# The sample token's stage and the output projection as one stage, in units of one output tile

### What does this kernel compute?

```
h = RMSNorm(x);  [q|k|v|g|z|xBC|dt] = h @ w_in
a = silu(g) * DilatedSWA(QKnorm(q), QKnorm(k), v; T5 relative bias)     (16 heads)
s = RMSNormGated(SSD(conv_silu(xBC), dt), z)                             (16 heads)
x_out = x + concat([a, s]) @ w_out
```

### Which lines change?

`Ahead`, `sample` and `finish` become one function, `tail`, without a barrier in it.

- SP loads the state, z, y, o and g first, then the weights in eight slabs of 256 output columns by half of the rows (four slabs of the y half, then four of the attention half), with the keys, x and the values among them. Twelve small loads are issued by ScalarE.
- DVE does the dt chain, the state and the z product before the key scores.
- The projection runs as 16 units of 24 matmuls: output tile `u % 8`, first all eight tiles with the y half, then with the attention half. Each unit sums in one of three banks and is added to x by DVE (`take_out`), so x is added to twice.
- Key scores, softmax and the product with the values stand between the units of the y half; the attention row becomes a column through two small matmuls instead of a store and a load.
- Outputs are stored tile by tile after units 8 to 15.

The diff, cut to its core:

```diff
-            sp.wait_ge(att_ready, 1)
-            sp.dma_start(scr["att_s"], att[:, :]).then_inc(stored, 16)
+            def load_w(n):
+                half, pair = n // PAIRS, n % PAIRS
+                rows = slice(KT, KM) if half == 0 else slice(0, KT)
+                sp.dma_start(w_raw[:, n % WR, :, :], io["w_outT"][:, rows, pair * SLAB:(pair + 1) * SLAB]).then_inc(w_in_[n % WR], 16)
+
+            sp.dma_start(ident[:, :], io["ident"]).then_inc(ident_in, 16)
+            sp.dma_start(st[:, :, :], io["state_s"]).then_inc(state_in, 16)
+            sp.dma_start(zT[:, :, :], tiles(scr["zT"])).then_inc(z_in, 16)
...
+            sp.dma_start(o_tok[:, :, :], scr["o"]).then_inc(o_in, 16)
+            sp.dma_start(gT[:, :, :], tiles(scr["gT"])).then_inc(g_in, 16)
+            load_w(0)
+            load_w(1)
+            for i in range(NP):
+                sp.dma_start(keys[:, i, :], cached(io["cache_k"], i)).then_inc(keys_in, 16)
+            load_w(2)
...
+            load_w(3)
             sp.wait_ge(state_ready, 1)
-            sp.dma_start(io["ssm_s"], st[:, :, :]).then_inc(stored, 16)
-            sp.wait_ge(stored, 32)
+            sp.dma_start(io["ssm_s"], st[:, :, :]).then_inc(state_stored, 16)
+            for n in range(WR, SLABS):
+                sp.wait_ge(done, 2 * (n - WR) + 2)
+                load_w(n)
...
-            act.wait_ge(small_in, 16 * 8)
+            act.dma_start(small[:, 0:1], scr["dtT"][:, C_S:C_S + 1], allow_slow_non_contiguous=True).then_inc(step_in, 16)
+            for i, name in enumerate(("dt_bias", "a_log")):
+                act.dma_start(small[:, 1 + i:2 + i], io[name].rearrange("(h o) -> h o", o=1)).then_inc(step_in, 16)
+            act.dma_start(xs[:, :], scr["xs"]).then_inc(loaded_x, 16)
+            act.dma_start(head_rows[:, :, :], io["head_rows"]).then_inc(heads_in, 16)
+            act.dma_start(cols[:, :], column(scr["q_own"], 0, KT), allow_slow_non_contiguous=True).then_inc(loaded_q, 16)
+
+            def high_w(n):
+                act.wait_ge(w_in_[n % WR], 16 * (n // WR + 1))
+                if n >= 3:
+                    act.wait_ge(done, 2 * n - 4)
+                act.copy(w_hi[:, n % 3, :, :], w_raw[:, n % WR, :, :]).then_inc(w_high, 1)
+
+            act.wait_ge(step_in, 48)
...
+            act.dma_start(near[:, :], io["near"]).then_inc(table_in, 16)
+            act.dma_start(rel[:, :], io["rel_bias"]).then_inc(table_in, 16)
             act.wait_ge(log_ready, 1)
             act.activation(small[:, 7:8], small[:, 6:7], ACTF.Ln).then_inc(logged, 1)
+            act.dma_start(qk[:, 0, :], head_column(scr["q_own"], 0), allow_slow_non_contiguous=True).then_inc(small_in, 16)
+            act.dma_start(qk[:, 1, :], head_column(io["k_own"], OWN), allow_slow_non_contiguous=True).then_inc(small_in, 16)
             act.wait_ge(decay_ready, 1)
             act.activation(factors[:, 1:2], small[:, 9:10], ACTF.Exp).then_inc(factors_ready, 1)
...
+            act.wait_ge(u_ready, 1)
+            act.activation(square[:, :, :], zT[:, :, :], ACTF.Square).then_inc(squared, 1)
+            high_w(0)
+            act.wait_ge(a_ready, 4)
+            act.wait_ge(ones_set, 4)
+            act.copy(mix_hi[:, 0:KT, 0:OWN], mix[:, 0:KT, 0:OWN]).then_inc(high, 1)
+            for part in range(2):
+                act.wait_ge(s_ready, (part + 1) * KT // 2)
+                some = slice(KT + part * KT // 2, KT + (part + 1) * KT // 2)
+                act.copy(mix_hi[:, some, :], mix[:, some, :]).then_inc(high, 1)
+            high_w(1)
+            high_w(2)
+            high_w(3)
             act.wait_ge(top_ready, 1)
...
+            high_w(4)
+            act.wait_ge(a_ready, 5)
+            act.copy(mix_hi[:, 0:KT, OWN:], mix[:, 0:KT, OWN:]).then_inc(high, 1)
+            for n in range(5, SLABS):
+                high_w(n)
...
+            dve.wait_ge(step_in, 48)
             own(dve.tensor_tensor(small[:, 4:5], small[:, 0:1], small[:, 1:2], ALU.add))
...
+            dve.wait_ge(loaded_x, 16)
+            dve.tensor_copy(wide[:, KT:, :], spread(xs[:, KT:], P)).then_inc(widened, 1)
             dve.wait_ge(abs_exp, 1)
             dve.tensor_scalar(small[:, 6:7], small[:, 5:6], 1.0, None, ALU.add).then_inc(log_ready, 1)
+            dve.wait_ge(loaded_q, 16)
+            dve.tensor_copy(wide[:, 0:KT, :], spread(cols[:, 0:KT], P)).then_inc(widened, 1)
...
+            dve.wait_ge(ones_set, 4)
+            column_of_y = y_own[:, :, OWN:OWN + 1].rearrange("p m o -> p (m o)")
+            own(dve.tensor_reduce(column_of_y, outer[:, :, :], axis=AX.X, op=ALU.add))
...
+            dve.tensor_tensor(zT[:, :, :], y_own[:, :, :], zT[:, :, :], ALU.mult).then_inc(u_ready, 1)
...
+            dve.wait_ge(summed, 1)
+            dve.tensor_scalar(means[0:ROWS, 0:COUNT], bank_f[0:ROWS, SUM_AT:SUM_AT + COUNT], EPS, None, ALU.add).then_inc(meaned, 1)
+            low_w(0)
+            dve.wait_ge(root_turned, 1)
+            for m in range(KT):
+                dve.scalar_tensor_tensor(out=mix[:, KT + m, :], in0=zT[:, m, :], scalar=ssd_col[:, m:m + 1], in1=bank_f[:, ROOT_AT:ROOT_AT + N_O],
+                                         op0=ALU.mult, op1=ALU.mult).then_inc(s_ready, 1)
+            low_mix(1, slice(KT, KT + KT // 2), slice(0, N_O))
+            low_mix(2, slice(KT + KT // 2, KM), slice(0, N_O))
+            low_w(1)
+            dve.wait_ge(q_made, 1)
+            score_keys(0)
+            take_out(0)
+            low_w(2)
+            take_out(1)
+            score_keys(1)
+            take_out(2)
+            score_keys(2)
+            take_out(3)
+            low_w(3)
+            dve.wait_ge(small_in, 16 * 4)
+            own(dve.tensor_tensor(prod[:, :], qk[:, 0, :], qk[:, 1, :], ALU.mult))
+            own(dve.tensor_reduce(s0[:, :], prod[:, :], axis=AX.X, op=ALU.add))
+            dve.wait_ge(s_turned, 1)
...
+            dve.tensor_scalar(top[:, 2:3], top[:, 1:2], -1.0, None, ALU.mult).then_inc(top_ready, 1)
+            take_out(4)
+            low_mix(0, A_OWN, slice(0, OWN))
+            take_out(5)
...
+            low_w(4)
             dve.wait_ge(mixed, 1)
...
+            dve.wait_ge(att_turned, 1)
...
+            dve.tensor_tensor(flat(mix[:, 0:KT, OWN:OWN + 1]), bank_f[:, ATT_AT:ATT_AT + KT], flat(gT[:, :, OWN:OWN + 1]), ALU.mult).then_inc(a_ready, 1)
+            low_mix(3, A_OWN, slice(OWN, N_O))
+            take_out(7)
+            for u in range(KT, UNITS):
+                if u % 2 == 0 and u // 2 + 1 < SLABS:
+                    low_w(u // 2 + 1)
+                take_out(u)
...
+            def unit(u):
+                n, m, half = u // 2, u % KT, u // KT
+                pe.wait_ge(w_split, n + 1)
+                if u < 3:
+                    pe.wait_ge(a_ready, 4)
+                else:
+                    pe.wait_ge(added, u - 2)
+                for k in range(KT):
+                    if half == 0 and k % (KT // 2) == 0:
+                        pe.wait_ge(low, k // (KT // 2) + 1)
+                    row = (KT if half == 0 else 0) + k
+                    at = slice(u % 2 * P, (u % 2 + 1) * P)
+                    hi, lo = w_hi[:, n % 3, k, at], w_lo[:, n % WR, k, at]
+                    out = out_banks[u % 3][:, 0:N_O]
+                    pe.matmul(out, hi, mix_hi[:, row, :], start=k == 0, stop=False)
+                    pe.matmul(out, hi, mix_lo[:, row, :], start=False, stop=False)
+                    last = pe.matmul(out, lo, mix_hi[:, row, :], start=False, stop=k == KT - 1)
+                last.then_inc(done, 1)
...
+            pe.wait_ge(widened, 2)
+            pe.wait_ge(a_ready, 4)
+            for m in range(KT):
+                last = pe.matmul(row_q[m // 4][:, m % 4 * P:(m % 4 + 1) * P], wide[:, m, :], ident[:, :], start=True, stop=True)
+            last.then_inc(q_made, 1)
+            pe.wait_ge(rwidened, 1)
...
+            for u in range(4):
+                unit(u)
+            pe.wait_ge(S_ready, NP)
...
+            last.then_inc(s_turned, 1)
+            unit(4)
+            pe.wait_ge(exped, 1)
+            pe.wait_ge(near_out, 1)
...
+            unit(5)
+            pe.wait_ge(back_out, 1)
+            pe.wait_ge(values_in, 16 * NP)
...
+            last.then_inc(mixed, 1)
+            unit(6)
+            unit(7)
+            pe.wait_ge(att_ready, 1)
...
+            last.then_inc(att_turned, 1)
+            pe.wait_ge(low, 4)
+            for u in range(KT, UNITS):
+                unit(u)
...
-            run(sample, ahead)
-            run(finish, ahead)
+        run(tail)
```

More of the change, by code:

```diff
@@ L1604, in _ @@
                     convolve(tile_at[u])
[L1608 to L1633, removed]
@@ L1646, in load @@
         tiles = lambda ap: ap.rearrange("(m p) n -> p m n", p=P)
[L1647 to L1682, removed]
@@ L1685, in sample @@
[L1685 to L1719, removed]
-        rate_exp, abs_ready, abs_exp, log_ready, logged, decay_ready = (
```

(41 more changed lines are left out.)

338 lines of the change are left out of this document (139 added, 199 removed).

### What does the profiler show before the change?

How to read it: one execution, slowest core, us unless ns; L and a number is a source line. 1 busy time by engine, 2 the same in 40 slices (tenths; PEclk the granted TensorE clock), 3 DMA queues, 4 the chain that set the end, 5 groups by cost and what they waited for, 6 DMA issues and landing times. The chain is left out here.

```text
span 1144.4 us, 18076 instructions; the slowest of 8 cores (1128.8 to 1144.4 us)
## 1 busy us (share of the span) xinstructions
PE 958.6 (84%) x7059; PEld 916.9 (80%) x7059; DVE 563.1 (49%) x1168; ACT 381.1 (33%) x633; POOL 164.6 (14%) x193
## 2 busy tenths in 40 slices
PE   2378688899899889699999989899999997834497
PEld 0257688899899889599899989899999997722497
DVE  0696546646554546554453454454534454307443
ACT  0644423313141212423333333333333346201231
POOL 0111000000000000022413232222223222000100
PEclk9989798999999889889999999998999998656589
DMA  8600141230222021222313031203031213019244
GB/s 194 192 1 2 52 99 57 77 94 29 77 70 89 32 77 47 67 100 70 123 35 114 24 119 54 86 32 111 10 108 61 60 61 116 14 16 312 91 133 126
DMA packets 59635, 92.48 MB, mean 81 GB/s; under 512 B 11935, under 2 KB 50767, under 8 KB 56080
## 3 DMA queue, kind: packets, MB, share of 16 engines
q1 hardware_dynamic: 56344, 87.41, 25.2%
q10 hardware_dynamic: 3208, 3.93, 1.2%
HBM read 80.40 MB, written 19.85 MB: 88 GB/s over the span
## 5 line engine op out<-in xcount | busy, mean ns | idle before, releaser
L969 PE MATMUL bank<-p_K_hi,p_w_hi 128*128 128x258 f32 (+5 forms) x592 | 191.5, 324 | 26.6 <-issue 11.7
L969 PE MATMUL bank<-p_w_hi,p_K_hi 128*128 128x256 f32 (+1 forms) x704 | 206.6, 293 | 0.0
L969 PE MATMUL bank<-p_w_hi,p_K_lo 128*128 128x256 f32 (+1 forms) x704 | 200.6, 285 | 0.0
L969 PE MATMUL bank<-p_w_lo,p_K_hi 128*128 128x256 f32 (+1 forms) x704 | 200.5, 285 | 0.0
L969 PE MATMUL bank<-p_K_lo,p_w_hi 128*128 128x258 f32 (+5 forms) x592 | 187.1, 316 | 0.0
L969 PE MATMUL bank<-p_K_hi,p_w_lo 128*128 128x258 f32 (+5 forms) x592 | 186.8, 316 | 0.0
L969 PEld LDWEIGHTS bank<-p_K_hi,p_w_hi 128*128 128x128 f32 (+1 forms) x592 | 116.3, 196 | 31.1 <-issue 19.3
L969 PEld LDWEIGHTS bank<-p_w_hi,p_K_hi 128*128 128x128 f32 (+1 forms) x704 | 133.1, 189 | 0.5
L969 PEld LDWEIGHTS bank<-p_w_lo,p_K_hi 128*128 128x128 f32 (+1 forms) x704 | 133.1, 189 | 0.0
L969 PEld LDWEIGHTS bank<-p_w_hi,p_K_lo 128*128 128x128 f32 (+1 forms) x704 | 132.7, 189 | 0.0
L969 PEld LDWEIGHTS bank<-p_K_lo,p_w_hi 128*128 128x128 f32 (+1 forms) x592 | 116.4, 197 | 2.6 <-issue 1.0
(11 more groups left out here) (287 smaller groups left out, 1826.8 us busy)
## 6 DMA issues: line engine op xcount, KB each, us to landing
p_w_raw<-w_slabs SPq DMA_DIRECT2D x26, 1024.0 KB, 5.3
p_table<-bias SPq DMA_DIRECT2D x16, 545.5 KB, 4.8
ahead_w_lo_raw<-w_outT SPq DMA_DIRECT2D x16, 512.0 KB, 3.9
p_K_lo_raw<-xT SPq DMA_DIRECT2D x3, 1536.0 KB, 19.8
bias<-rows SPq DMA_DIRECT2D x8, 384.0 KB
p_F_lo_raw<-xT ACTq DMA_DIRECT2D x2, 1408.0 KB, 32.6
bias<-rows SPq DMA_DIRECT2D x8, 321.0 KB
p_table<-bias SPq DMA_DIRECT2D x16, 160.0 KB, 4.6
```

Source lines behind the costliest of these rows:

```text
L969: last = pe.matmul(out, left, right, start=k == 0 and i == 0, stop=k == KT - 1 and i == 2)
```

### What were the times without the change?

| | |
|---|---|
| median of 3 runs | 1144.04 us (1138.91 to 1150.41) |
| profiled execution, its own time | 1146.16 us |
| span of its slowest core (core 2) | 1144.4 us; the others 1128.8 to 1144.3 |
| busy of the span | PE 84%, PEld 80%, DVE 49%, ACT 33%, POOL 14% |
| DMA | 92.48 MB, mean 81 GB/s |
| mean granted TensorE clock | 0.905 to 0.912 of full speed on the eight cores |

### What was expected?

The tail was taken as bound by its order, not by an engine: z product at 1045.6, unit 0 at 1064.7, last matmul at 1126.1, span's end at 1132.3, so a median of 1132.0 us, range 1126 to 1142.

### What happened to the run time?

The edit saved 0.71% of the run time.

The changed kernel takes 1137.49 us (median of 15 runs); the kernel before took 1146.55 us in 15 runs beside it. The ratio is 0.9929 [0.9902, 0.9957]: 0.7% faster, where 1132.0 us and 1.05% were forecast. The medians hold a few executions in which the cores of a die ran at a lower granted clock (one of the 15 took 1199.19 us); the ratios and comparisons leave those out. The profiled execution took 1138.66 us, with a span of 1136.9 us on core 4 (1108.2 to 1136.9 over the cores). On core 4 SP's first issue behind the project stage stands at 1021.72, 0.42 later than in the earlier trace rows, and the tail behind it takes 115.2 us; it was 123.1, and 111.0 was forecast.

What follows compares the result with a forecast made beforehand.

Steps and rivals of the forecast that it cites:

- within 1%: Whole kernel: time differs from the kernel before by less than 1%, chance 0.45.
- the one to which it gave 0.50: Whole kernel: faster than the kernel before by over 1%, chance 0.50.
- step 1: From SP's first issue of the sample stage at 1021.30 to the z product's end at 1045.6, before 1070.65.
- the delay of cols: Landing of the column load on ScalarE's queue beside large loads: 3.5 us taken, between bounds of 0 and 12.
- the spread of the factors: Operation after the dt chain, ahead of the state update: 2.05 us, carried over from the earlier profile.
- Rival C: ScalarE's issues held up beside SP's, seven at 2.1 us: 12 us instead of 3.5, 1140.5 us; chance 0.22.
- Rival B: Small loads not delayed at all: first projection unit 3.5 us earlier, at 1061.2, total 1128.5 us; chance 0.24.
- E: y_own or o_tok comes as late as 1055, z product or sums end 12 us later: 1144 us; chance 0.03.
- Step 2: From z product to unit 0: 17.9 us of norm and scaling plus 1.2 for half a split, start at 1064.7.
- Step 3: The projection units: matmuls, work between them, waits of 1.7 and 2.2, 1.0 for a clock fall; sum 61.4 us.
- Rival D: TensorE's clock stays at 1.2 GHz through the y half: +16 us, 1148 us, slower than before; chance 0.08.
- Step 4: From the last matmul at 1126.1 to the span's end at 1132.3: addition and issue 1.0, then 5.2 us.

Runs made afterwards that it cites:

- Held large loads: Changed kernel, but SP issues the state load and all that follows only once cols has landed; 1130.33 and 1157.17 us in two runs, tail 106.5 us.
- half the pieces: Changed kernel, but only 512 of the 1024 four-byte pieces of cols are loaded, the rest set to zero; 7.6 us from issue to copy, tail 110.9 us.
- six on SP: Changed kernel with ScalarE's six first loads, cols included, back on SP's queue ahead of the large loads; 0.9857 of the kernel before, tail 107.4 us.

### Where the prediction held and where it failed

The forecast was 5.5 us short, inside its range; the gain of 0.7% lies in the case "within 1%", to which it gave 0.45, and not in the one to which it gave 0.50. Against the profiled execution it was 4.6 (1138.66 against 1134.1): 0.4 in the later first issue and 4.2 in the tail, which its own steps split so:

| step | predicted | after, core 4 |
|---|---|---|
| first issue to the end of the z product | 24.3 | 32.2 |
| to unit 0 | 19.1 | 18.9 |
| unit 0 to the last matmul | 61.4 | 59.1 |
| to the end of the span | 6.2 | 4.9 |

That the total came within 5 us is in part luck: step 1 was 7.9 us too short, and steps 2 to 4 together 3.8 too long.

**Step 1 failed**, by 7.9 us, in two terms. The mis-sized one is the delay of cols: "I take 3.5 us, nearer the lower end", because ScalarE's queue holds nothing large. Measured were 9.9 (16.1 against 6.2 undisturbed; 5.3 to 10.4 over the cores), nearer the upper bound of 12. The choice between the bounds went by a wrong reason: that a small load's own queue is empty did not help, as both queues went through the same 16 DMA engines (75.9% and 8.4% of them). Held large loads gave 2.65 us from issue to copy, company 11.0, half the pieces in company 7.6; that shows the company and the count of pieces as causes. From 1030 to 1032 us 513 packets of ScalarE's queue went through beside 514 of SP's, so each small piece went through together with one packet of a large load. The Trainium skill states (DMA: Bandwidth & Descriptors, section Queues, rings and completion order) that each DMA engine takes turns between the queues that have work for it, packet by packet. The equal counts agree; how many pieces go in one turn they do not show. Turns alone do not explain the slow start: a_log, 0.1 KB, took 5.2 us to land, and from 1024 to 1028 ScalarE's queue had 80 packets through beside 803. What holds it there stays open.

The other term, 1.5 us, is the spread of the factors: 2.05 was carried over from the earlier trace rows, but there PE had just worked and the granted clock stood at 0.91; now PE had idled 7.4 us, the granted clock stood at 0.50 (1.2 GHz), and the 16 matmuls took 3.54. They did so in the versions with early factors too, with six on SP behind only 0.18 idle us, again at a granted clock of 0.50.

**Rival C** named a delay (12) and a time (1140.5) not far from the measured ones, but its mechanism was wrong: on this core ScalarE's issues took 0.32 to 1.39 us, not 2.1. It was SP that stood, 3.59 us in the issue of skip_col and 11.39 in two weight loads. The rule on a descriptor generator locked for exclusive use, which the prediction cited from the Trainium skill (Perfetto Trace Analysis, section DMA Instruction — HWDGE (DVE, Sync)), does not show in the issue times of this stage: ScalarE issued cols within 0.53 us during SP's 3.59. What came late was the landing. Whether the making of descriptors takes part in the slow start behind the issues, no run here separates. **Rival B** is refuted in place (copy at 11.5 to 16.6 on all cores), and **E** too: no wait for y_own or o_tok. Something like E came up once the small loads were mended: with six on SP, TensorE waited for o_tok and DVE for ssd_col behind y_own, until 23 to 26 us behind the first issue on the slowest core, in place of the 34 that E assumed.

**Step 2 was right** to 0.2, the chain from z to unit 0 being the old one plus a half split.

**Step 3 was 2.3 too long.** The waits were 0.73 and 1.92, predicted 1.7 and 2.2; the values' product took 5.32 (5.5). **Rival D** is refuted: over the 54 us from 1078 on the granted clock was 1.00, so the 1.0 set aside for a fall was not needed.

**Step 4 was 1.3 too long**: the span ends 4.9 us after the last matmul.

The order itself does what steps 2 and 3 said. Unit 0 starts 51.1 us behind the first issue, where the projection began 67.4 behind it (1088.7 less 1021.30); of these 16.3 us the work and the waits between the matmuls take back 10.5 (59.1 from the first to the last in place of 48.6), and the shorter end behind them gives 2.1, which leaves the 7.9 by which the tail is shorter.

### What carries over to other kernels?

In this stage a small load was priced by its pieces and by what else the DMA engines moved, not by its bytes or by an empty queue: one of many four-byte pieces belongs ahead of the large loads in time, or its reader behind the first work that can do without it. When several loads feed one chain, mending the late one uncovers the next: here 8.2 us of earlier factors gave 6 of a shorter tail, because DVE then waited for a column that stood behind the large loads in SP's queue, and TensorE for o_tok. Whether that column, put ahead of them, would give more was not tested. Durations of short matmuls carry over only with the state that TensorE was in.

### What was not expected?

Cores that reach the tail late were hit hardest. In the changed kernel cores 1, 3, 4 and 6 (first issue at 1014.7 to 1021.7) waited 11.4 to 13.2 us from the issue of cols to its copy, the other four (997.2 to 1007.0) 8.8 to 10.6; their tails were 113.8 to 116.0 against 111.0 to 113.3. In the second profile of the same kernel the two latest cores (1017.9 and 1019.4) again had the longest tails, 115.3 and 114.8, but a core at 1015.2 had 112.3. Before, three of the four late cores (2, 5 and 6, 1019.3 to 1021.4) had the shortest tails, 121.2 to 123.1, and the fourth (core 0, 1017.7) the longest, 126.4. So the median tail over the cores fell by 10.5 us (124.1 to 113.6) and the span of the slowest core by 7.5. That the traffic of the other cores does this was not tested.
